# Gate and up products of two branches spread over the delta-net's steps, in a two-layer decoder trunk on one core

### What does this kernel compute?

```python
for layer in range(2):
    proj = rmsnorm(x) @ w_in[layer]              # pool | moba qkv | delta-net qkv, b, a, z | gates
    gates = sigmoid(proj[..., OFF_GATE:]).reshape(B, S, 3, 1024)
    y_pool = pool_mixer(p_in) @ w_up_pool[layer]           # 256 -> 1024
    y_moba = moba_attention(mq, mk, mv) @ w_up_moba[layer] # 256 -> 1024
    y_dn = deltanet_mixer(...) @ w_up_dn[layer]            # 512 -> 1024, 8 heads of 64, chunks of 64
    merged = gates[:, :, 0] * y_pool + gates[:, :, 1] * y_moba + gates[:, :, 2] * y_dn
    x = x + merged @ w_out[layer]
    x = x + memory_cross_attention(...)
    x = x + (dense swiglu if layer == 0 else sum over experts e of combine_e * swiglu_e(h))
```

### Which lines change?

The units of the pool and moba gates, and the first halves of the up units, are taken out of the merging loop. They are multiplied in pieces of six 128x512 matmuls, 40 pieces in each iteration of the delta-net, at fixed places between its products; their sigmoids, products and sums go into a buffer `S` of 128x8x512. The merging loop keeps, per output tile, the delta-net's gate and half an up unit, and adds `S`. The loops over iterations and tiles are written out instead of looped by the engines. TensorE no longer waits for the last parts of an iteration before the next one's first units. The weight stream is reordered to fit. In the experts' fused turns, gathered tile 3 is copied out before the output parts 2 and 3 instead of after them. To make room, the prefix count over 32 flags is made by five shifted additions, in place of a 32x32 table of constants, its product and a sum.

```diff
+                def gate_part(it, n, b, q):
+                    s = gate_slot(it, n, b)
+                    if q == 0:
+                        pe.wait_ge(split_full[s], 1).then_inc(split_full[s], -1)
+                        take(b)
+                    for k in (2 * q, 2 * q + 1):
+                        last = prod3(ps[:, b, :], w_hi[:, s, k * P:(k + 1) * P], w_lo[:, s, k * P:(k + 1) * P],
+                                     h_hi[:, k, :], h_lo[:, k, :], k == 0, k == KT - 1)
+                    if q == 3:
+                        last.then_inc(gate_act, 1)
+                def up_part(it, n, b):
...
+                    take(b)
+                    for k in (2 * b, 2 * b + 1):
+                        c = (n % 2) * HALF + k * P
+                        last = prod3(ps[:, b, :], w_hi[:, s, c:c + P], w_lo[:, s, c:c + P],
+                                     B_hi[:, k, :], B_lo[:, k, :], k == 2 * b, k == 2 * b + 1)
+                    last.then_inc(up_dve, 1)
+                def recurrence_part(it, n, half):
+                    if n == NC - 1:
+                        up_part(it, 2, half)
+                    else:
+                        q = 2 + 2 * n + half
+                        gate_part(it, 2 + q // 8, q // 4 % 2, q % 4)
-                with pe.Fori(0, PAIRS // 2):
+                for it in range(PAIRS // 2):
...
+                    for b in range(2):                      # after the transposes of v
+                        for q in range(4):
+                            gate_part(it, 0, b, q)
...
+                    for q in range(4):                      # after the products of k with k and q
+                        gate_part(it, 1, 0, q)
...
+                    for q in range(2):                      # after the transposes of A
+                        gate_part(it, 1, 1, q)
                     for l in range(1, LEVELS):
                         for g in range(2):
...                                                          # MT by XX
+                        if l < 3:
+                            gate_part(it, 1, 1, l + 1)
+                        else:
+                            up_part(it, (l - 3) // 2, (l - 3) % 2)
                         for g in range(2):
...                                                          # XT by P1, P1 by XT
+                    up_part(it, 1, 1)
...
+                    for q in range(2):                      # after U and W
+                        gate_part(it, 2, 0, q)
                     for n in range(NC):
...                                                          # W, Q by the state
+                        recurrence_part(it, n, 0)
...                                                          # the state's and output's products
+                        recurrence_part(it, n, 1)
+                    for b in range(2):
+                        up_part(it, 3, b)
...
-                    for g in range(2):                      # the end of an iteration
-                        pe.wait_ge(dve_pe, 1).then_inc(dve_pe, -1)
-                with pe.Fori(0, KT):
-                    for s in range(3):
-                        unit(s, s % 2, h_hi, h_lo).then_inc(to_act, 1)
...
+                for n in range(KT):
+                    h = n % 2
+                    unit(tail_slot(n // 2, 2 * h), h, h_hi, h_lo).then_inc(to_act, 1)
...
+                    for k in range(4):
+                        c = h * HALF + k * P
+                        last = prod3(ps[:, 2 + h, :], w_hi[:, s, c:c + P], w_lo[:, s, c:c + P],
+                                     B_hi[:, 4 + k, :], B_lo[:, 4 + k, :], k == 0, k == 3)
# ScalarE: after the rsqrts, at level 2, and during the recurrence
+                def gate_out(it, n, b):
+                    s = gate_slot(it, n, b)
+                    act.wait_ge(gate_act, 1).then_inc(gate_act, -1)
+                    act.sem_inc(split_free[s], 1)
+                    fn(moba_gate[n] if b else S[:, 4 * it + n, :], ps[:, b, :], ACT.Sigmoid, acc_free[b])
+                    high(s)
# VectorE: after levels 4 and 5, and twice at the iteration's end
+                def merge(it, n):
+                    acc = S[:, 4 * it + n, :]
+                    dve.wait_ge(up_dve, 1).then_inc(up_dve, -1)
+                    v(V.tensor_tensor(acc, acc, ps[:, 0, :], ALU.mult), acc_free[0])
+                    dve.wait_ge(up_dve, 1).then_inc(up_dve, -1)
...
+                    v(V.tensor_tensor(moba_gate[n], moba_gate[n], ps[:, 1, :], ALU.mult), acc_free[1])
+                    v(V.tensor_tensor(acc, acc, moba_gate[n], ALU.add))
# the experts, VectorE
                     gathered(1)
+                    dve.wait_ge(to_dve, 1).then_inc(to_dve, -1)
+                    v(V.tensor_copy(hg[:, 3, :], ps[:, GB[3], 0:2 * CAP]))
+                    weights(wnext, GB[3], 2 * CAP)
...
                     outputs(2, ws[turn])
                     outputs(3, ws[turn])
-                    dve.wait_ge(to_dve, 1).then_inc(to_dve, -1)
-                    weights(ws[turn], GB[3], 2 * CAP)
-                    v(V.tensor_copy(hg[:, 3, :], ps[:, GB[3], 0:2 * CAP]), acc_free[GB[3]], hg_full)
+                    v(V.tensor_copy(ws[turn], wnext))
```

More of the change, by code:

```diff
@@ L42 @@
 UNIT = KT * P
+S_AT = 11116
+FILL_UNITS = 10
+DN_UNITS = 8
+DN_AT = 8
+TAIL_AT = DN_AT + 2 * (DN_UNITS + FILL_UNITS)
 PART_UNITS = 3 * FT
@@ L80 @@
 C_JNUM = C_JPART + NQ
-C_JLT = C_JNUM + NJ + 1
-NCST = C_JLT + NQ * NQ
+NCST = C_JNUM + NJ + 1
 def constants():
@@ L132, in constants @@
     c[:, C_JNUM:C_JNUM + NJ + 1] = np.arange(NJ + 1)
-    c[:, C_JLT:C_JLT + NQ * NQ] = (q[None, :] < q[:, None]).reshape(-1)
     return c
@@ L166, in program @@
         B_lo = sb("B_lo", [P, KT, SEQ], F32R)
-        AR_COLS = 12900
+        AR_COLS = S_AT + KT * SEQ
         with ExitStack() as same:
@@ L263, in program @@
         sqs = [(tA[:, :], tE[:, :]), (flat(aq[0]), flat(kd[0]))]
+        assert at[0] <= S_AT, at[0]
+        at[0] = S_AT
+        S = arena(KT, SEQ)
+        moba_gate = [EE[0][:, 0, :], EE[1][:, 0, :], EE[0][:, 1, :], EE[0][:, 0, :]]
         at[0] = 0
@@ L266, in program @@
         at[0] = 2 * ST * D + TT * SLOTS + 2 * ST * SEQ
-        jw = arena(NQ, NQ)
+        before = [arena(NQ // 2 + NQ) for _ in range(2)]
+        arena(NQ * NQ - 3 * NQ)
         jw2 = arena(NJ + 1, NQ)
@@ L281, in program @@
         ws = [arena(ST) for _ in range(2)]
+        wnext = arena(ST)
         gu, low, hid = ([t[:, i * CAP:(i + 1) * CAP] for i in range(2)] for t in (tB, tD, tC))
@@ L295, in program @@
         final = arena(KT, SEQ)
-        gts = [tB, tC, tD]
+        gts = [tB, tC]
         load_x = sem("load_x")
@@ L316, in program @@
         to_dve = sem("to_dve")
+        gate_act = sem("gate_act")
+        up_dve = sem("up_dve")
         act_pe = sem("act_pe")
@@ L343, in program, with gate_slot, up_slot, dn_slot @@
         GB = (6, 7, 0, 1, 6, 7, 0, 1)
+        def gate_slot(it, n, b):
+            return (DN_AT + it * (DN_UNITS + FILL_UNITS) + DN_UNITS + 2 * n + b + (n >= 2)) % RING
+        def up_slot(it, n):
+            return (DN_AT + it * (DN_UNITS + FILL_UNITS) + DN_UNITS + (4 if n < 2 else 9)) % RING
+        def dn_slot(it, u):
+            return (DN_AT + it * (DN_UNITS + FILL_UNITS) + u) % RING
+        def tail_slot(i, k):
+            return (TAIL_AT + 3 * i + k) % RING
         block = ctx.enter_context(nc.Block())
@@ L692, in _ @@
                 pe.wait_ge(act_pe, 1).then_inc(act_pe, -1)
-                with pe.Fori(0, PAIRS // 2):
+                def gate_part(it, n, b, q):
[9 more added lines that the diff above has]
+                def up_part(it, n, b):
+                    s = up_slot(it, n)
+                    if n % 2 == 0 and b == 0:
+                        pe.wait_ge(split_full[s], 1).then_inc(split_full[s], -1)
+                    take(b)
[11 more added lines that the diff above has]
+                for it in range(PAIRS // 2):
                     for u in range(2):
-                        unit(u, u, h_hi, h_lo).then_inc(split_free[u], 1)
+                        s = dn_slot(it, u)
+                        unit(s, u, h_hi, h_lo).then_inc(split_free[s], 1)
                     for g in range(2):
@@ L773, in _ @@
                         last.then_inc(to_dve, 1)
-                    for g in range(2):
-                        pe.wait_ge(dve_pe, 1).then_inc(dve_pe, -1)
-                with pe.Fori(0, KT):
-                    for s in range(3):
-                        unit(s, s % 2, h_hi, h_lo).then_inc(to_act, 1)
-                    pe.wait_ge(split_full[3], 1).then_inc(split_full[3], -1)
-                    pe.wait_ge(dve_pe, 1).then_inc(dve_pe, -1)
[L782 to L785, removed]
+                for b in range(2, 4):
+                    pe.sem_inc(acc_free[b], 1)
+                for n in range(KT):
+                    h = n % 2
+                    unit(tail_slot(n // 2, 2 * h), h, h_hi, h_lo).then_inc(to_act, 1)
+                    if n == 0:
```

(102 more changed lines are left out.)

6 lines of the change are left out of this document (3 added, 3 removed).

### Where does the old version spend its time?

The page is one execution under the profiler, slowest core; times in us unless marked ns, Lnnn a source line. Parts: engine busy times, 40 slices in busy tenths (PEclk is TensorE's granted clock), DMA queues, the critical chain, the costliest instruction groups (busy, mean ns, idle before and its releaser), DMA issues. The chain is left out here.

```text
span 3298.9 us, 54191 instructions
## 1 busy us (share of the span) xinstructions
PE 2669.5 (81%) x17712; PEld 2132.6 (65%) x17712; DVE 1442.4 (44%) x2143; ACT 964.6 (29%) x1407; POOL 697.5 (21%) x498
## 2 busy tenths in 40 slices
PE   3677576998658999966775769986689999999997
PEld 2436565786436878744465657864468888888885
DVE  3237464224432202132364642144236666666664
ACT  2222131222313313221220302223124444444452
POOL 1101020343212434311010203432112221111220
PEclk8878687999879999987886879998769999999998
DMA  3101010222201222211010102221004555554551
GB/s 128 39 10 43 3 52 2 83 92 76 68 26 58 96 83 96 72 56 39 13 40 2 52 2 87 91 77 64 26 26 153 193 192 181 163 175 163 184 192 71
DMA packets 72212, 269.53 MB, mean 82 GB/s; under 512 B 8224, under 2 KB 8480, under 8 KB 71328
## 3 DMA queue, kind: packets, MB, share of 16 engines
q1 hardware_dynamic: 71680, 264.29, 24.1%
q10 hardware_dynamic: 288, 2.10, 0.2%
HBM read 264.26 MB, written 2.10 MB: 81 GB/s over the span
## 5 line engine op out<-in xcount | busy, mean ns | idle before, releaser
L405 POOL TENSOR_TENSOR w_lo<-raw,w_hi 128x1024 fp32r<-128x1024 f32 x230 | 554.9, 2413 | 1856.3 <-POOLq L404 1856.3
L959 ACT ACTIVATE w_hi<-raw 128x1024 fp32r<-128x1024 f32 x490 | 511.4, 1058 | 752.4 <-ACTq L958 751.7
L464 PE MATMUL ps<-h_hi,w_lo 128*128 128x512 f32 x1152 | 476.7, 414 | 81.2 <-PEq L474 46.0
L465 PE MATMUL ps<-h_lo,w_hi 128*128 128x512 f32 x1152 | 469.6, 408 | 0.0
L466 PE MATMUL ps<-h_hi,w_hi 128*128 128x512 f32 x1152 | 466.4, 405 | 0.0
L1576 DVE TENSOR_TENSOR w_lo<-raw,w_hi 128x1024 fp32r<-128x1024 f32 x260 | 347.4, 1336 | 87.1 <-DVEq L1575 86.8
L603 PE MATMUL ps<-AR 64*64 64x64 f32 x4992 | 234.3, 252 | 131.8 <-PEq L729 50.9
L497 PE MATMUL ps<-B_lo,w_hi 128*128 128x320 f32 x1232 | 332.4, 345 | 0.2 <-issue 0.2
L464 PEld LDWEIGHTS ps<-h_hi,w_lo 128*128 128x128 f32 x1152 | 225.5, 196 | 156.0 <-issue 102.3
L603 PEld LDWEIGHTS ps<-AR 64*64 64x64 f32 x4992 | 213.2, 163 | 147.1 <-issue 145.6
L496 PE MATMUL ps<-B_lo,w_lo 128*128 128x160 f32 x1232 | 299.5, 243 | 0.0
(11 more groups left out here) (358 smaller groups left out, 4303.0 us busy)
## 6 DMA issues: line engine op xcount, KB each, us to landing
raw<-wst SPq DMA_DIRECT2D x490, 512.0 KB, 3.3
C<-cst SPq DMA_DIRECT2D x1, 2285.5 KB, 9.1
X<-x_t SPq DMA_DIRECT2D x1, 2048.0 KB, 14.9
AR<-mem_t ACTq DMA_DIRECT2D x2, 1024.0 KB, 5.2
out_t<-AR SPq DMA_DIRECT2D x1, 2048.0 KB, 6.3
wsmall<-wsm SPq DMA_DIRECT2D x1, 448.0 KB, 14.8
tD<-pos SPq DMA_DIRECT2D x1, 256.0 KB, 10.3
vecs<-vec SPq DMA_DIRECT2D x1, 99.0 KB, 14.7
```

The costliest lines, as they stand in the source:

```text
L405: nc.gpsimd.tensor_tensor(w_lo[:, s, :], raw[:, s, :], w_hi[:, s, :].bitcast(F32), ALU.subtract).then_inc(pool_own, 1)
L464: mm(acc, wlo, xhi, start=start, stop=False)
L465: mm(acc, whi, xlo, start=False, stop=False)
L959: nc.scalar.activation(w_hi[:, s, :], raw[:, s, :], ACT.Copy).then_inc(to[s], 1)
```

### How long did it take before?

| what | value |
| --- | --- |
| time, median of two runs | 3302.32 us |
| the profiled execution's own time | 3300.7 us |
| its span | 3298.9 us |
| TensorE busy | 2669.5 us (81%), 17712 matmuls |
| VectorE busy | 1442.4 us (44%) |
| ScalarE busy | 964.6 us (29%) |
| GpSimd busy | 697.5 us (21%) |
| granted TensorE clock, mean | 0.878 of full speed |
| HBM read | 264.26 MB, 81 GB/s |

### Faster or slower?

The edit saved 4.2% of the run time.

The changed kernel takes 3164.82 us (3164.20 and 3165.44) against 3302.32 us, a ratio of 0.9584 with a 95% interval of 0.9541 to 0.9626. That is 137.5 us less, where 197 us less was forecast. Timed again later, in more rounds, it took 3169.47 us against 3310.62 us, 0.9575 (0.9559 to 0.9591).

A forecast was written before the change was run, and what follows sets the result against it. TensorE was taken to bound the merging loop. 3302 - 224 (matmuls removed) + 28 (net delta-net cost) - 4 (experts) gave 3102 us, stated as 3105 us, range 3070 to 3150 us.

The forecast's parts named there:

- What leaves the merging loop: Merging loop: 480 of 768 matmuls go in each layer, 112 us, 224 us in both; 67 us a layer stays.
- What the pieces cost in the delta-net: Delta-net: moved matmuls partly hide in TensorE's holes; 20 us an iteration less savings, net 7 us, 28 us in all.
- the levels: Delta-net levels: each piece goes behind the two groups' first products, so all 1.4 us shows, 7 us in five levels.
- the recurrence: Delta-net recurrence: two 1.4 us pieces fit nearly whole in a step if the clock rises; perhaps 3 us for eight steps.
- the larger blocks: Delta-net: larger blocks, the one ahead of the recurrence and VectorE's merges at the end together add about 10 us an iteration.
- the dropped wait: End of a delta-net iteration: dropping the 7.75 us wait saves about 6 us.
- The hole of 8.1 us ahead of the k products: Delta-net, before the k products: TensorE idles 8.1 us, counted among the holes where moved matmuls can partly hide.
- The gain of 7 us from full clock: Delta-net: small products run at full clock as TensorE stays busy, saving about 7 us an iteration.
- The experts' tile: Experts: the change to tile 3 may give 4 us.
- The rival in which nothing hides: Delta-net: clock stays at half, 960 matmuls add 450 us where 224 went; about 3520 us; chance of slower 0.02.

### Why was the prediction wrong in its size?

The measured outcome is a gain of 137.5 us, 3302.3 to 3164.8 us, and its main cause is that 480 of 768 matmuls left, in each of two layers, a loop that TensorE alone bounded. The loop fell from 181.1 to 68.2 us, 112.9 us a layer. In the delta-net, where this work of 112 us a layer was put, the stage grew from 341.9 to 392.0 us in layer 0. The waits that the change drops at the end of each iteration saved about 15 us of it (9.4 and 6.0 us in the trace), so about 65 us of the 112 us stood in the way. The other 47 us or so found idle time of TensorE or were paid for by its clock, which rose from 0.78 to 0.94 there; these two were not taken apart.

- **What leaves the merging loop: held.** The forecast was 112 us a layer, 67 us staying. Measured were 112.9 and 68.2 us.
- **What the pieces cost in the delta-net: the step that failed.** The forecast put 20 us on an iteration: 7 us in the levels, 3 us in the recurrence, and 10 us for the larger blocks of pieces and VectorE's merges at the end. Against it stood 13 us of savings, 6 us from the dropped wait and 7 us from full clock, which left 7 us net and 28 us in all. Measured in the first iteration were 11.2, 2.9 and 18.7 us, less 9.4 us from the dropped wait, or about 23.5 us net; the second iteration is 26.7 us longer. With 50.2 us in layer 0 and 46.1 us in layer 1 that is 96 us in all. So the larger blocks were the term most undersized, the levels the next, and the 7 us for full clock did not come on top. That the pieces' own time on TensorE is what came back was tested: with one matmul of six in each piece, and every hand-over, sigmoid and merge in place, the stage took 344.0 us in place of 392.0 us.
- **The hole of 8.1 us ahead of the k products was counted as room for the first eight pieces. It was not.** Their PSUM banks 0 and 1 held the transposed v until VectorE had multiplied it. TensorE waited 5.0 us for the bank, began at half clock, and needed 14.0 us for what is 11.2 us of work; the k products came 10.9 us later, so that hardly any of this block was hidden. With the transposed v in banks 4 and 7 the stretch fell from 21.1 to 13.4 us and the kernel from about 3168 to 3147.0 us. The Trainium skill ("Perfetto Trace Analysis", Optimization Strategy) says that the same gap repeating on the engine that should be busy can mean that PSUM has no room for the next tile. The trace agrees in part: the bank wait of 5.0 us stands at the same place in both iterations, but there was room, since banks 4 and 7 could take the transposed v.
- **The levels: the mechanism held, the size was too small.** A level is one doubling step of the triangular system, a chain through two groups of heads. The forecast was that a piece behind the second group's first products shows whole, 1.4 us in each of five levels, 7 us. Measured were 8.0 us over four levels and 3.2 us more behind them, where a second piece stands: 11.2 us in all. A level at full clock grew by 1.8 us (7.8 to 9.6 us), and one by 3.3 us, with the granted clock at 0.85. With the four pieces in the wait between the groups' first products the four levels took 34.0 us in place of 41.3 us, where they had been 33.3 us before the change, and the kernel took 3135.7 us in place of about 3168 us. Part of this is the clock: of levels at full clock alone, four take 31.3 us without pieces, 34.0 us with the pieces in the wait and 38.3 us with them behind it.
- **The recurrence: held.** It was priced at 3 us for eight steps. From its first product to the end of its last 64x64 product it takes 36.4 us where it took 33.5 us, and the clock rose from 0.56 to 1.00 there. (A step was read as about 5 us; 106 matmuls of 32 a step in 15 us make it 4.5 us.) The merges at the end and their pieces then cost 4.8 us more, again a bank: the last two up pieces wait 5.0 us for VectorE's merge and start at half clock ahead of the last transposes.
- **The dropped wait: held, a little more than said.** The forecast was 6 us an iteration; in the trace it was 9.4 us after the first and 6 us after the second. With the two waits at an iteration's end put back the kernel took 3200.0 us, 32 us more.
- **The gain of 7 us from full clock: not to be had apart.** Where the small products of the recurrence ran faster, that is already in its 2.9 us. The k products fell from 9.4 to 5.8 us, but the four pieces behind them (5.9 us) took more than that, and the blocks that had waited for a bank started at half clock themselves.
- **The experts' tile: smaller.** The stretch between the output projection of layer 1 and the end became 2 us shorter, against 4 us forecast; the copy of tile 3 was not tried alone.
- **The rival in which nothing hides did not come.** It was told as about 3520 us; its own terms add up to 3528 us. The clock in the delta-net did not stay at half: it was 0.94.

With the transposed v in banks 4 and 7 and the levels' pieces in front of the second group's products, the kernel took 3108.5 us, beside 3169.5 us for the change as it stands: in layer 0, 30 of the 50 us that came back are the places of these twelve pieces of an iteration.

The other 20 us are open in their parts: the last up pieces' wait was read in the trace and not tried elsewhere, and how much of the rest is the clock and how much the order of the products was not taken apart.

### What carries over to other kernels?

When work is moved into another engine's waits, look for two things before counting a hole as room: that the accumulator bank is free when the hole begins, not when it ends, and that the filler stands in front of the product which waits, not behind it. At full clock the same four pieces cost 7.0 us or 2.7 us by which side of a wait they stood on. And look at the loop's end for waits that only guard an order nobody needs: two of them, in each of four iterations, were worth 32 us of 3200 us.

### What did the runs show of the hardware?

TensorE's clock can fall in a stretch with more work than one that keeps it. Before the change the level from 332.80 to 340.60 us ran at a granted clock of 1.00 with TensorE busy 6.08 of 7.80 us; after it the level from 347.27 to 358.37 us shows 0.85 with 9.29 of 11.10 us busy, and its neighbours of the same products 1.00. With the transposed v in other banks and the levels' pieces moved, the whole stage ran at 0.97 in place of 0.94, and in the first iteration the block of gate pieces, which then follows the transposes of v without a gap, ran at 1.00, where it had 0.79 behind 5.0 us of idle time. In the second iteration of that kernel the block started at half clock without a gap ahead of it (0.89 over its first 11 us), so the clock can be low there without such a gap too. 0.79 and 0.85 are means of the two levels, 1.2 and 2.4 GHz, over the stretch.

At half clock a 128x512 matmul started 0.43 us after the one before it, and at full clock 0.233 us. The Trainium skill ("TensorE: Matmul & The Clock Gate", "Wait — 56ns, not 53.3ns?") gives 426.7 ns at half clock for 512 columns, and this trace agrees (0.43 us); at full clock it gives 215.7 ns, for which these float32r passes take 0.233 us, and the measurement is what counts here.
